# Splitting the first two input loads of a transformer-layer kernel and asking for the rest later

### What is the reference?

```python
def _rmsnorm(x, g):
    xf = x.astype(jnp.float32)
    y = xf * lax.rsqrt(jnp.mean(xf * xf, axis=-1, keepdims=True) + EPS)
    return (y * g.astype(jnp.float32)).astype(x.dtype)

def reference(x, mem, norm_mix_pre, w_in, ...):
        h = _rmsnorm(x, norm_mix_pre[l])
        proj = h @ w_in[l]
        q = proj[..., :ATTN_WIDTH].reshape(B, S, DIFF_HEADS, 2, DIFF_HEAD_DIM)
        k = proj[..., ATTN_WIDTH:2 * ATTN_WIDTH].reshape(B, S, DIFF_HEADS, 2, DIFF_HEAD_DIM)
        v = proj[..., 2 * ATTN_WIDTH:3 * ATTN_WIDTH].reshape(B, S, DIFF_HEADS, DIFF_V_DIM)
        u = proj[..., 3 * ATTN_WIDTH:]
        q, k = _rope(q, cos, sin), _rope(k, cos, sin)
        o_attn = _diff_attention(q, k, v, lam)
        ...
```

### What does the change do?

The load of chunk 0 becomes two loads of 256 KB, weights first, each with a semaphore of its own. Chunk 1 is split likewise, and SyncE issues it and all later loads only once the weights of chunk 0 have landed. The high part of chunk 0's tokens moves from ScalarE to VectorE, ahead of VectorE's other work. Chunk 1's products are made in three runs behind separate waits, like chunk 0's. The matmuls on constant data go from 21 to 15.

```diff
+EAGER = 2
-WARM_UP = 21
+WARM_UP = 15
...
-                for k in range(KD):
+                for k in range(EAGER):
+                    if k:
+                        sp.wait_ge(head_in[0], 16)
+                    sp.dma_start(w_raw[W_K][:, k], a["head"][k, :, :BANK]).then_inc(head_in[k], 16)
+                    sp.dma_start(xs_raw[:, k], a["head"][k, :, BANK:]).then_inc(first_x_in[k], 16)
+                for k in range(EAGER, KD):
                     sp.dma_start(head_raw[:, k], a["head"][k]).then_inc(head_in[k], 16)
...
                 for k in range(KD):
                     w_split(W_K, (k,))
-                    act.activation(xs_hi[k], by_block(xs_raw[:, k]), ACT.Copy).then_inc(xs_hi_done, 1)
+                    if 0 < k < EAGER:
+                        act.wait_ge(first_x_in[k], 16)
+                    if k:
+                        act.activation(xs_hi[k], by_block(xs_raw[:, k]), ACT.Copy).then_inc(xs_hi_done, 1)
...
+                dve.wait_ge(first_x_in[0], 16)
+                dve.tensor_copy(xs_hi[0], by_block(xs_raw[:, 0])).then_inc(first_xs_hi_done, 1)
                 dve.wait_ge(gain_in, 16)
                 for k in range(KD):
                     w_low(W_K, (k,))
-                    dve.wait_ge(xs_hi_done, k + 1)
+                    if k:
+                        dve.wait_ge(xs_hi_done, k)
+                    else:
+                        dve.wait_ge(first_xs_hi_done, 1)
...
-                def first_chunk_keys():
-                    pe.wait_ge(w_hi_done, 1)
-                    pe.wait_ge(xs_hi_done, 1)
+                def eager_keys(k):
+                    pe.wait_ge(w_hi_done, k + 1)
+                    if k:
+                        pe.wait_ge(xs_hi_done, k)
+                    else:
+                        pe.wait_ge(first_xs_hi_done, 1)
                     for t in range(TOGETHER):
-                        pe.matmul(ps[:, k_bank(t)], xs_hi[0][:, t], w_hi[W_K][0], start=True, stop=False)
-                    pe.wait_ge(w_lo_done, 1)
+                        pe.matmul(ps[:, k_bank(t)], xs_hi[k][:, t], w_hi[W_K][k], start=(k == 0), stop=False)
+                    pe.wait_ge(w_lo_done, k + 1)
                     for t in range(TOGETHER):
-                        pe.matmul(ps[:, k_bank(t)], xs_hi[0][:, t], w_lo[W_K][0], start=False, stop=False)
-                    pe.wait_ge(xs_lo_done, 1)
+                        pe.matmul(ps[:, k_bank(t)], xs_hi[k][:, t], w_lo[W_K][k], start=False, stop=False)
+                    pe.wait_ge(xs_lo_done, k + 1)
                     for t in range(TOGETHER):
-                        pe.matmul(ps[:, k_bank(t)], xs_lo[0][:, t], w_hi[W_K][0], start=False, stop=False)
+                        pe.matmul(ps[:, k_bank(t)], xs_lo[k][:, t], w_hi[W_K][k], start=False, stop=False)
...
-                first_chunk_keys()
-                for k in range(1, KD):
+                for k in range(EAGER):
+                    eager_keys(k)
+                for k in range(EAGER, KD):
                     pe.wait_ge(w_lo_done, k + 1)
                     pe.wait_ge(xs_lo_done, k + 1)
                     together(W_K, k_bank, k, k_mm)
```

More of the change, by code:

```diff
@@ L350, in build @@
         own_hi_done, own_lo_done = sem("own_hi_done"), sem("own_lo_done")
+        first_x_in = [sem(f"first_x_in{k}") for k in range(EAGER)]
         head_in = [sem(f"head_in{k}") for k in range(KD)]
+        first_xs_hi_done = sem("first_xs_hi_done")
         xs_hi_done, xs_lo_done, xs_used = sem("xs_hi_done"), sem("xs_lo_done"), sem("xs_used")
```

### Where does the old version spend its time?

One profiled execution on the slowest core, in us unless ns is written; L12 is line 12 of the kernel. 1 busy time (PEld: TensorE's weight loads), 2 busy tenths in 40 slices (PEclk: granted clock), 3 DMA queues, 4 the chain that ended last, 5 costly groups with the idle time before them and its releaser, 6 DMA issues.

```text
span 594.1 us, 8239 instructions; the slowest of 8 cores (589.4 to 594.1 us)
## 1 busy us (share of the span) xinstructions
PE 583.6 (98%) x3270; PEld 508.5 (86%) x3270; DVE 380.5 (64%) x554; ACT 309.1 (52%) x507; POOL 36.1 (6%) x83
## 2 busy tenths in 40 slices
PE   9999999999999999999999999999999999999996
PEld 8888988888888888799977999988888888888884
DVE  3586857556755547898646866656675655655634
ACT  5668633444655445777754755535554634435422
POOL 0112000100000000000002010000000100000001
PEclk9999999999999999999998999999999999999999
DMA  8995272232142222430298484442466365465301
GB/s 228 320 315 177 90 233 82 76 108 90 67 145 84 71 99 80 142 143 1 96 300 242 143 284 142 142 177 72 158 230 250 141 233 193 149 219 198 142 1 71
DMA packets 24726, 91.12 MB, mean 153 GB/s; under 512 B 6736, under 2 KB 7760, under 8 KB 17904
## 3 DMA queue, kind: packets, MB, share of 16 engines
q1 hardware_dynamic: 24688, 90.60, 45.1%
HBM read 89.54 MB, written 1.05 MB: 152 GB/s over the span
## 4 chain that ended last, share of the span: by engine, by line
PE 91%; DMA 4%; DVE 2%; ACT 2%; issue 1%; SPq 0%; DVEq 0%; POOLq 0%; POOL 0%; ACTq 0%
PE banks L157 22%; PE banks L159 22%; PE banks L158 22%; PE banks L1826 8%; PE banks L1822 5%; PE banks L1547 3%; DMA raws<-in_stream 3%; PE banks L1537 2%; PE banks L1527 1%; PE banks L1528 1%; PE banks L1496 1%; DMA keys_raw<-in_head 1%; PE banks L1820 1%; ACT ring_hi L753 1%; PE banks L1678 1%
## 5 line engine op out<-in xcount | busy, mean ns | idle before, releaser
L1250 DVE TENSOR_TENSOR ring_lo<-raws,ring_hi 128x2048 fp32r<-128x2048 f32 x52 | 117.7, 2289 | 35.3 <-ACT ring_hi L753 35.1
L753 ACT ACTIVATE ring_hi<-raws 128x2048 fp32r<-128x2048 f32 x52 | 98.0, 1915 | 8.3 <-DMA raws<-in_stream 6.0
L157 PE MATMUL banks<-w_lo,x_hi 128*128 128x512 f32 x192 | 76.4, 398 | 0.0
L159 PE MATMUL banks<-w_hi,x_lo 128*128 128x512 f32 x192 | 75.0, 390 | 0.0
L158 PE MATMUL banks<-w_hi,x_hi 128*128 128x512 f32 x192 | 74.8, 390 | 0.0
L1826 PE MATMUL banks<-hT,ring_hi 128*128 128x512 f32 x210 | 53.6, 393 | 0.0
L157 PE MATMUL banks<-ring_lo,act_hi 128*128 128x512 f32 x128 | 49.8, 389 | 0.0
L158 PE MATMUL banks<-ring_hi,act_hi 128*128 128x512 f32 x128 | 49.8, 389 | 0.0
L159 PE MATMUL banks<-ring_hi,act_lo 128*128 128x512 f32 x128 | 49.8, 389 | 0.0
L1826 PEld LDWEIGHTS banks<-hT,ring_hi 128*128 128x128 f32 x210 | 37.5, 189 | 6.5
L159 PEld LDWEIGHTS banks<-w_hi,x_lo 128*128 128x128 f32 x192 | 36.0, 188 | 7.7
(11 more groups left out here) (249 smaller groups left out, 1350.4 us busy)
## 6 DMA issues: line engine op xcount, KB each, us to landing
raws<-in_stream SPq DMA_DIRECT2D x52, 1024.0 KB, 5.8
x_raw<-in_xT SPq DMA_DIRECT2D x12, 512.0 KB, 4.6
x_row<-in_x SPq DMA_DIRECT2D x12, 512.0 KB, 5.4
keys_raw<-in_head SPq DMA_DIRECT2D x8, 512.0 KB, 10.0
keys_raw<-in_w_in SPq DMA_DIRECT2D x8, 512.0 KB, 8.9
first_rows<-in_first_rows SPq DMA_DIRECT2D x4, 576.0 KB, 13.3
v_raw<-in_w_in SPq DMA_DIRECT2D x4, 512.0 KB, 16.4
own_raw<-in_own_xT SPq DMA_DIRECT2D x4, 288.0 KB, 10.9
```

What stands on the lines that cost most here:

```text
L157: pe.matmul(out, w_hi, x_lo, start=start, stop=False)
L159: return pe.matmul(out, w_lo, x_hi, start=False, stop=stop)
L753: act.activation(ring_hi[ring_slot(j)], raws[raw_slot(j)], ACT.Copy).then_inc(ring_hi_done, 1)
L1250: dve.tensor_tensor(ring_lo[ring_slot(j)], raws[raw_slot(j)], f32(ring_hi[ring_slot(j)]), ALU.subtract).then_inc(ring_lo_done, 1)
```

### What were the times without the change?

| what | value |
|---|---|
| time, median of 2 runs | 592.98 us (592.95 to 593.01) |
| the profiled execution's own time | 595.98 us |
| its span, slowest core (core 6) | 594.1 us |
| spans of the other seven cores | 589.4 to 591.4 us |
| TensorE (PE) busy | 583.6 us, 98% |
| VectorE (DVE) busy | 380.5 us, 64% |
| ScalarE (ACT) busy | 309.1 us, 52% |
| longest waits of PE | 2.1 us for `oT_lo`, 1.0 us for `v_all`, 1.0 us at the start |
| mean granted TensorE clock, all cores | 0.997 to 0.999 |

### Did it help?

Change in run time: +0.34%.

The change made the kernel slower. It took 596.11 us, median of 40 runs, against 593.78 us for the kernel before, median of 39 runs of the same comparison; the ratio is 1.0034 with a 95% interval of 1.0024 to 1.0045, so 0.34%, about 2 us. The profiled execution took 596.53 us; its slowest core, core 3, has a span of 594.5 us, and the eight spans go from 590.5 to 594.5. Ratios leave out runs in which a die (four of the eight cores) ran at a reduced clock (0.82 to 0.95) from beginning to end, and means by core leave out the cores of such a die; in the last pair of experiments only two runs and one run were left for a ratio, so that pair is read by core.

What follows compares the result with a forecast made beforehand. TensorE, busy 98% of the span, was taken as the bound, so an earlier start comes off the end: 1.8 us gained, less 0.3 for waits left, giving 591.5 us, range 590.2 to 593.4.

Steps and rivals of the forecast that it cites:

- The round trip of chunk 1: Chunk 1's loads at the start: asked for at 5.3 us, weights about 8.4, tokens 9.0; TensorE waits about 0.4 us.
- 0.3 for waits: Start of the kernel: 0.3 us taken off the 1.8 us gain for TensorE waits left.
- just holds: Chunk 5, at ScalarE at 16.68 us before, goes to about 18.1 and 20.7; needed split near 22.5.
- The rival named in the prediction: Chunks 2 to 5 over 3.5 us behind, TensorE stalls at chunk 5 beyond its gain: about 593.8 us; no separate chance.

Runs made afterwards that it cites:

- the last pair of experiments: Changed kernel with five constant-data matmuls behind chunk 0 and two behind chunk 1, beside the changed kernel as it is: mean core spans 592.27 and 592.84 us.

### Why was the prediction wrong?

**The main cause.** SyncE now waits for the weights of chunk 0 before it asks for chunk 1 and everything behind it, at 5.1 to 5.7 us instead of 1.6. The DMA engines run empty meanwhile: from 4.2 to 7.2 us a core receives 144 GB/s instead of 301, and up to 12 us 0.76 MB less in all (155 against 219 GB/s). Chunk 2 comes 2.5 us later, and TensorE, ready earlier than before, stalls for it and starts its products 1.0 us later than before. With only that wait taken out of the changed kernel the ratio to before was 0.9994 (0.9973 to 1.0015); with only that wait put into the kernel before it was 1.0035 (1.0016 to 1.0054), against 1.0034 for the whole change.

**What held.** The first weights were put at 5.3 us and came at 5.17 to 5.80; the first real matmul was put at 6.6, 1.8 us earlier than before, and came at 6.79 to 7.30, 1.4 us earlier in the mean. The round trip of chunk 1, from the request to the landing, was sized fairly for four cores and too short for the other four: its weights were put at 8.4 and reached ScalarE at 7.83 to 9.40, and its products were to start at 9.8 and did so at 9.65 to 9.95 on cores 1, 3, 4 and 7 and at 10.9 to 11.3 on the rest, where TensorE waited for its data. So of the 1.4 us won at the first matmul the mean core had 0.8 left when chunk 1's products started (10.45 against 11.24), before anything was lost at chunk 2. The price of the trip was taken from the 2.1 us in which a load of 4 KB landed. The Trainium skill, "DMA: Bandwidth & Descriptors", section "Anatomy of one DMA — SWDGE (gpsimd) path", puts a fixed part of about 2.0 us on each DMA of the gpsimd path. The 4 KB load here goes through SyncE's queue, another path; it landed in 1.6 to 2.2 us by core in the two traces, near that figure but no test of it.

**The step that failed: slack was checked at chunk 5 and not at chunk 2.** The prediction let chunk 1's products end at 12.5 us and counted this as the gain, 1.8 us, less 0.3 for waits. It said that later chunks come about 1.4 us later, for which it gave no working, and tried this on chunk 5, which "just holds". Chunk 5 did hold: no core waited for it. Chunk 2 has the least slack. Core 6 before, its weights at ScalarE and the start of its products:

```profile
10.71 0.72 ACT L634 ACTIVATE w_hi<-keys_raw,gain_mix_pre 128x512 fp32r<-128x512 f32 x1
...
14.38 0.39 PE L157 MATMUL banks<-w_lo,xs_hi 128*128 128x512 f32 x1
```

Its data came at 10.27 us in the mean before, and a chunk's products can start about 2.25 us behind the start of its split (13.39 to 15.64 on core 3 after the change). By the prediction's own 1.4 us that gives 10.27 + 1.4 + 2.25 = 13.9 us, well behind 12.5: of the gain of 1.8 us only a few tenths were left, before anything else was wrong. On core 6, which the prediction read, nothing was left: 10.71 + 1.4 + 2.25 = 14.36, against 14.38 before.

**A size that was off.** The lateness was 2.5 us at chunk 2, not 1.4. The prediction let the stream run at 325 GB/s as soon as chunk 1 was asked for. On core 3 of the changed kernel the slices of 0.3 us show 143, 280, 376, 294, 362 GB/s from 6.6 us on, and then mostly slices between 82 and 246; the mean of all cores from 7.2 to 12 us is 250 GB/s, against 311 before. Why the rate stays lower for these 5 us is open. Chunk 2, asked for at about 6.6, also shares the engines with five more loads issued behind it in 3.5 us. With 2.5 us the products start near 10.27 + 2.5 + 2.25 = 15.0 us, which is the measured mean.

**A cost that was not in the sum.** The clock. On three of eight cores of the profiled execution it went to half, 1.2 GHz, after TensorE had stood 2.2 to 2.9 us, and three groups of matmuls took 1.6 us more. The metric takes the slowest of eight cores, so it is enough that one falls. Taken off the three cores, 1.6 us would make the longest span of that execution 592.9 instead of 594.5 us (an estimate). The clock is not the main cause, though: with only the wait put into the kernel before, one core of eight fell at the start of the profiled execution, and the whole loss was there. With the idle stretches filled with matmuls on constant data no core fell at the start of the profiled execution, and the mean core was 0.6 us shorter than the changed kernel's on the same chip, uncertain by 0.8 us either way; how much of the 2 us of the slowest core is the clock's stays open. The Trainium skill, "TensorE: Matmul & The Clock Gate", section "HAM oscillation — how this bites in real kernels", describes this form, waits for a DMA between groups of products after which the clock is throttled again; these traces agree for those three cores.

**The rival named in the prediction**, its strongest way to a loss, had the right mechanism, an emptied queue and a stall larger than the gain, but put it at chunk 5 and asked for a lateness of over 3.5 us for it; 2.5 us at chunk 2 were enough. Its 593.8 us was also short of the 596.11 measured. The kernel before took 593.78 us in that comparison, not the 592.98 known before, which puts 0.8 us of the distance to the forecast of 591.5 on the level alone.

### What carries over to other kernels?

To let a first small load have the DMA engines to itself, hold back only as much as the later consumers can spare. An empty queue delays all that stands behind it: here 3 us at half the rate, and a lower rate for some us more, made 2.5 us. The chunk to check is the one with the least slack, here the next but one, and not the one that comes latest. Where TensorE starts earlier, each slack shrinks by the gain as well as by the lateness, so subtract both. And where the metric is the slowest of many cores, a stall of two or three microseconds can cost more than itself, as the clock may fall behind it on one of them: here 1.6 us more on three of eight cores.

### Unexpected

- A stall's length alone does not tell whether the clock falls. Stalls of 1.8 us (core 3 of the changed kernel with four matmuls put ahead of chunk 2), 2.0 us (two cores of the one with 21 warm-ups), 2.2 us (core 4 of the changed kernel) and 3.3 us (core 7 of the kernel before with the wait alone) ended in half clock; stalls of 1.9, 2.3, 2.7, 2.8 and 3.3 us did not on other cores. What else decides was not found.
- The kernel before has the same event elsewhere. Its slowest core, 594.1 us, waited 2.1 us for `oT_lo` and ran at a mean granted clock of 0.91 from 310 to 330 us:

```profile
core 6: us, PE busy (x) PEld busy (x) DVE busy (x) ACT busy (x) POOL busy (x), PEclk, DMA share, GB/s
...
310.00:330.00 20.00, 17.94 (x88) 15.01 (x87) 13.92 (x14) 8.97 (x13) 3.88 (x6) 0.91 0.82 245
```

- The first data come early on some cores and late on others, in either kernel: by 4.2 us four cores have 0.32 to 0.45 MB and four 0.04 to 0.09 before the change, 0.36 to 0.43 and 0.02 to 0.08 after it. In the changed kernel the four early cores are those with the long stalls ahead of chunk 2 (2.2 to 2.9 us), and all three falls of the clock are among them. What makes a core early or late was not found.
- Split loads without the wait do not bring the first weights early on every core: they were at ScalarE between 4.58 and 7.60 us, a spread of 3.0 us, against 0.6 us with the wait.
